# Splitting the next layer's modulation between the mixer and the second norm

### Which function is being tuned?

```python
mod = jnp.einsum('bd,ldm->lbm', jax.nn.silu(c), w_ada) + b_ada[:, None, :]
for l in range(DEPTH):
    shift1, scale1, gate1, shift2, scale2, gate2 = jnp.split(mod[l][:, None, :], 6, axis=-1)
    h = rms_norm(x, norm1_g[l]) * (1.0 + scale1) + shift1
    p = h @ w_in[l]
    y_rwkv = rwkv7_mixer(p[..., :RWKV_COLS], ...)
    y_ret = retention_mixer(p[..., RWKV_COLS:RWKV_COLS + RET_COLS])
    y_pool = pool_mixer(p[..., RWKV_COLS + RET_COLS:], ...)
    mixed = jnp.concatenate([y_rwkv, y_ret, y_pool], -1) @ w_out[l]
    x = x + gate1 * mixed
    h = rms_norm(x, norm2_g[l]) * (1.0 + scale2) + shift2
    y = moe_ffn(h, w_router[l], ...)      # 64 experts and a shared one
    x = x + gate2 * y
return rms_norm(x, final_g)
```

### What was edited?

Blocks 4 to 7 move in the ring from ahead of the output projection to behind it. In the kernel the first group of four matmul blocks goes away; blocks 0 and 1 now stand ahead of the triangular solve, 2 and 3 behind it, and 4 to 7 in the second norm in the place of `keep_busy`. The six matmuls that add the three copies move behind the router's logits, into another bank; ScalarE's copies move along. The sync engine's wait counts follow the new order.

```diff
-ITEMS += [("next", _m) for _m in range(8)] + [("out", _i) for _i in range(N_OUT)]
+ITEMS += [("next", _m) for _m in range(4)] + [("out", _i) for _i in range(N_OUT)]
+ITEMS += [("next", _m) for _m in range(4, 8)]
 ITEMS += [("shared", _i) for _i in range(3)]
...
# ScalarE
-                act.wait_ge(S["next_handed"], l * 8 + 5)
-                copy(nextr[0], bank[6][:, 0:T], "next_handed")
...
-                act.wait_ge(S["next_handed"], l * 8 + 7)
-                copy(nextr[1], bank[3][:, 0:T], "next_handed")
+                act.wait_ge(S["next_handed"], l * 8 + 5)
+                copy(nextr[0], bank[3][:, 0:T], "next_handed")
...
-                act.wait_ge(S["next_handed"], l * 8 + 9)
-                copy(nextr[2], bank[6][:, 0:T], "next_handed")
+                act.wait_ge(S["next_handed"], l * 8 + 7)
+                copy(nextr[1], bank[6][:, 0:T], "next_handed")
...
-                    if n == 0:
-                        act.wait_ge(S["next_handed"], l * 8 + 11)
-                        turned_sums(3, 0, 2, nextmod).then_inc(S["next_handed"], 1)
...
                 modulate(1)
+                act.wait_ge(S["next_handed"], l * 8 + 9)
+                copy(nextr[2], bank[1][:, 0:T], "next_handed")
                 act.wait_ge(S["logits_full"], 1)
...
                 copy(identR[:, :], K("ident"), "htok_copied")
+                act.wait_ge(S["next_handed"], l * 8 + 11)
+                turned_sums(4, T, 2, nextmod).then_inc(S["next_handed"], 1)
...
# TensorE
                 pe.wait_ge(S["kret_scaled"], 1)
-                next_rows(l, range(0, 4), 6)
...
-                next_rows(l, range(4, 6), 3)
+                next_rows(l, range(0, 2), 3)
                 level(0, False)
...
-                next_rows(l, range(6, 8), 6)
+                next_rows(l, range(2, 4), 6)
...
-                        for j in range(2):
-                            for r in range(3):
-                                last = mm(bank[3][:, P * j:P * j + P], nextr[r][:, j * P:j * P + P], K("ident"),
-                                          r == 0, r == 2)
-                        last.then_inc(S["next_handed"], 1)
...
-                keep_busy(1, 14)
+                next_rows(l, range(4, 8), 1)
                 for k in range(DC):
                     pe.wait_ge(S["h_ready"], DC + k + 1)
...
                 last.then_inc(S["logits_full"], 1)
+                pe.wait_ge(S["next_handed"], l * 8 + 10)
+                for j in range(2):
+                    for r in range(3):
+                        last = mm(bank[4][:, T + P * j:T + P * j + P], nextr[r][:, j * P:j * P + P], K("ident"),
+                                  r == 0, r == 2)
+                last.then_inc(S["next_handed"], 1)
```

More of the change, by code:

```diff
@@ L336, in _, with mods_ahead @@
             sp.dma_start(con[:, 2 * P:], consts[:, 2 * P:]).then_inc(S["consts_rest"], 16)
+            def mods_ahead(i):
+                return sum(kind == "mod" for kind, _ in ITEMS[:i])
             def load_item(l, i):
@@ L374, in _ @@
                         else:
-                            before = {"in": 0, "next": N_IN, "out": N_IN + 8, "shared": N_IN + 8 + N_OUT}[kind]
-                            sp.wait_ge(mix_used, l * N_PE + before + m + 1)
+                            sp.wait_ge(mix_used, l * N_PE + i - MIXRING - (N_MOD if kind != "in" else
+                                                                           mods_ahead(i - MIXRING)) + 1)
                             sp.sem_inc(S["sync_steps"], 1)
@@ L1027, in _ @@
                 for i in range(N_OUT):
-                    dve.wait_ge(mix_used, l * N_PE + N_IN + 8 + i + 1)
+                    dve.wait_ge(mix_used, l * N_PE + N_IN + 4 + i + 1)
                     for j in range(2):
@@ L1423, in level @@
                         if g == 3 and isinstance(lv, int) and lv == 0:
-                            pe.wait_ge(S["next_handed"], l * 8 + 8)
+                            pe.wait_ge(S["next_handed"], l * 8 + 6)
                             pe.sem_inc(S["sync_steps"], 1)
@@ L1478, in _ @@
                     if n == 0:
-                        pe.wait_ge(S["next_handed"], l * 8 + 10)
+                        pe.wait_ge(S["next_handed"], l * 8 + 8)
                         pe.sem_inc(S["sync_steps"], 1)
-                        for j in range(2):
-                            for r in range(3):
-                                last = mm(bank[3][:, P * j:P * j + P], nextr[r][:, j * P:j * P + P], K("ident"),
-                                          r == 0, r == 2)
-                        last.then_inc(S["next_handed"], 1)
                     pe.wait_ge(S["u_copied"], n + 1)
@@ L1551, in _ @@
                 pe.wait_ge(S["sel_ready"], 1)
+                pe.wait_ge(S["next_handed"], l * 8 + 12)
                 mm(bank[4][:, 0:NEXP], K("incl"), sel[:, 0, :])
```

### What does the profiler show before the change?

One profiled execution on the slowest core, in us unless ns is written; L12 is line 12 of the kernel. 1 busy time (PEld: TensorE's weight loads), 2 busy tenths in 40 slices (PEclk: granted clock), 3 DMA queues, 4 the chain that ended last, 5 costly groups with the idle time before them and its releaser, 6 DMA issues.

```text
span 1662.2 us, 28521 instructions
## 1 busy us (share of the span) xinstructions
PE 1606.9 (97%) x11760; PEld 1187.8 (71%) x11760; DVE 544.7 (33%) x1053; ACT 402.8 (24%) x763; POOL 16.9 (1%) x26
## 2 busy tenths in 40 slices
PE   3999999999999999999999999999999999999998
PEld 2887988666666667666568879886666666676665
DVE  6496655111111111111225866651111111111113
ACT  3032213222222222222121322132222222222222
POOL 0002000000000000000000020000000000000000
PEclk8999999999999999999999999999999999999998
DMA  9987013999999999995679961139999999999952
GB/s 382 376 295 271 6 46 110 380 417 418 417 417 418 419 417 418 416 408 222 235 259 331 319 235 45 52 112 381 417 418 417 417 418 418 418 417 416 405 221 102
DMA packets 128476, 528.01 MB, mean 318 GB/s; under 512 B 11351, under 2 KB 51229, under 8 KB 86813
## 3 DMA queue, kind: packets, MB, share of 16 engines
q1 hardware_dynamic: 124240, 525.41, 79.8%
q10 hardware_dynamic: 4172, 1.68, 0.4%
HBM read 526.00 MB, written 1.05 MB: 317 GB/s over the span
## 4 chain that ended last, share of the span: by engine, by line
PE 94%; DVE 2%; DMA 2%; ACT 1%; issue 0%; SPq 0%; PEld 0%; PEldq 0%; DVEq 0%
PE bank L1216 90%; PE bank L1219 4%; DMA scratch<-in_w_ada 1%; DMA ring<-in_we_up 1%; ACT scratch L495 1%; DVE hT L809 1%; DVE scratch L950 0%; DVE rstd L763 0%; DVE rstd L1199 0%; DVE scratch L989 0%; DVE hT L1206 0%; ACT hT L518 0%; DVE hT L788 0%; ACT scratch L612 0%; ACT rstd L498 0%
## 5 line engine op out<-in xcount | busy, mean ns | idle before, releaser
L1216 PE MATMUL bank<-scratch 128*64 128x256 f32 (+5 forms) x3864 | 488.6, 379 | 5.5 <-ACT scratch L495 4.8
L1216 PEld LDWEIGHTS bank<-scratch 128*64 128x64 f32 (+2 forms) x3864 | 310.2, 153 | 165.2 <-issue 79.6
L495 ACT COPY scratch<-bank 128x512 f32<-128x512 f32 (+3 forms) x341 | 184.7, 547 | 953.8 <-PE bank L1216 873.1
L1216 PE MATMUL bank<-ring,scratch 128*64 128x256 f32 (+1 forms) x2800 | 379.4, 426 | 5.0 <-DMA ring<-in_we_up 3.6
L1216 PEld LDWEIGHTS bank<-ring,scratch 128*64 128x64 f32 x2800 | 198.8, 138 | 165.7 <-issue 80.2
L1216 PE MATMUL bank<-hT,ring 128*128 128x256 f32 x1184 | 264.1, 384 | 5.6 <-ACT hT L518 5.6
L1216 PEld LDWEIGHTS bank<-hT,ring 128*128 128x128 f32 x1184 | 227.0, 193 | 37.8 <-issue 6.1
L1132 DVE SCALAR_TENSOR_TENSOR y_lower<-bank,scratch,y_upper 128x512 fp32r<-128x512 f32 x128 | 96.1, 751 | 329.4 <-ACT y_upper L685 329.4
L1122 DVE TENSOR_REDUCE scratch<-bank 64x1 f32<-64x2 f32 x64 | 9.7, 151 | 404.4 <-PE bank L1216 404.4
L1216 PE MATMUL bank<-onehots_turned,y_upper 128*128 128x256 f32 x512 | 130.2, 293 | 3.1 <-DVE y_lower L1132 3.1
L685 ACT ACTIVATE y_upper<-bank,scratch 128x512 fp32r<-128x512 f32 x128 | 87.9, 687 | 157.1 <-PE bank L1216 157.1
(11 more groups left out here) (207 smaller groups left out, 902.6 us busy)
## 6 DMA issues: line engine op xcount, KB each, us to landing
ring<-in_we_gate SPq DMA_DIRECT2D x70, 1024.0 KB, 9.9
ring<-in_we_up SPq DMA_DIRECT2D x70, 1024.0 KB, 14.0
ring<-in_we_down SPq DMA_DIRECT2D x70, 1024.0 KB, 11.7
scratch<-in_we_gate SPq DMA_DIRECT2D x64, 1024.0 KB, 10.2
scratch<-in_we_up SPq DMA_DIRECT2D x64, 1024.0 KB, 14.2
scratch<-in_we_down SPq DMA_DIRECT2D x64, 1024.0 KB, 12.6
ring<-in_w_ada SPq DMA_DIRECT2D x48, 1024.0 KB, 7.2
ring<-in_w_in SPq DMA_DIRECT2D x24, 1024.0 KB, 10.4
```

What stands on the lines that cost most here:

```text
L495: nc.scalar.copy(out_, in_).then_inc(S[told], 1)
L1216: return nc.tensor.matmul(out_, lhsT, rhs, start=start, stop=stop, **kw)
```

### How long did it take before?

| | |
|---|---|
| median of 3 runs | 1664.27 us (1663.8 to 1664.52) |
| profiled execution, own time | 1663.97 us |
| profiled execution, span | 1662.2 us |
| mean granted TensorE clock | 0.986 |
| TensorE matmul busy | 1606.9 us (97%) |
| share of the chain that ended last | PE 94%, DVE 2%, DMA 2%, ACT 1% |

### What happened to the run time?

The edit hardly moved the run time (-0.38%).

The changed kernel takes 1658.6 us (median of 11 runs, 1652.77 to 1659.85). The kernel before, run beside it, takes 1664.27 us (median of 11, 1661.29 to 1667.72). The ratio is 0.9962, with a 95% interval of 0.9951 to 0.9973: 0.38% faster. The profiled execution takes 1658.59 us, its span is 1656.8 us, and its mean granted clock is 0.985. TensorE is busy for 1600.4 us, 6.5 us less than before, chiefly because the idle matmuls, 3.29 us in each layer, are gone. The lines named here count 4 or 5 higher in the changed kernel (L1216 is now L1220, L1219 is L1223, L495 is L500).

What follows compares the result with a forecast made beforehand. TensorE was taken to bound the kernel from the retention stage to the experts; 2.6 us of work per layer, 5.2 us for two, with the open clock made about 6 us likeliest: 1658.3 us, range 1654.5 to 1662 us.

Steps and rivals of the forecast that it cites:

- clock term: Behind the second norm: even odds the first layer's loss, about 2.9 us, goes; less that the second layer gains one.
- Retention stage: Four blocks taken out, 3.66 us of TensorE; about 0.4 us of waiting for modv appears; about 3.3 us per layer won.
- The norm's gap: Second norm: four blocks at 3.66 us with their closing matmul just fit into 4.07 us, costing 0 to 0.2 us.
- The join (six matmuls that add the three copies) behind the logits: Behind the router's logits: the join has nothing to hide under and costs about 1.5 us per layer.
- The join's leaving the u stage: U stage: six matmuls (1.56 us) leave, baring a 0.57 us wait for ScalarE's copy of u; about 0.9 us won.
- Work in all: Both layers, without the clock: 3.3 + 0.9 - 1.5 - 0.1 is 2.6 us per layer, 5.2 us for two.
- Late weights: Second norm: blocks' later loading should arrive in time; in the adverse case a late block holds up logits some 2 us per layer.
- the other side: Both layers fall to 1.2 GHz behind the norm and a block is late: 3 + 3 + 4 us back, near 1669 us; slower 0.06.

### Why was the prediction right in its sum, and what its clock term missed?

The main cause of the gain is the work taken off the retention stage: four blocks of the next layer's modulation, 3.66 us of TensorE per layer, moved into the wait of the second norm, where 14 idle matmuls had stood. With the matmuls of four blocks put back into the retention stage the changed kernel takes 1664.98 us instead of 1658.6 us, which is the time before. Point by point:

- **Retention stage: 3.3 us per layer were forecast.** The starts show 3.42 us. The new wait for ScalarE's copies to `modv` came as foreseen, at 0.43 us.
- **The norm's gap: four blocks were to fit at a cost of 0 to 0.2 us.** They fit: the router's logits start 3.99 us after the first block, against 4.07 us after the first idle matmul. That the gap is then full is shown by two more blocks, with which the logits start after 5.64 us and the kernel takes 3.7 us longer, of which the trace places 2.5 us.
- **The join (six matmuls that add the three copies) behind the logits: 1.5 us with nothing to hide under.** It takes 1.39 us. With the join done three times the kernel takes 6.2 us more, of which the trace places 5.4 us.
- **The join's leaving the u stage (the matmuls behind the triangular solve that wait for ScalarE's copies of x and u): 0.9 us won.** This term was too large: the stage is 0.56 us shorter. The forecast had counted the wait of 0.57 us that becomes bare, but took the join at its listed length of 1.56 us. From start to start it took 1.39 us; the 12 instructions ahead of the wait now show their full 1.55 us instead of 1.39 us, and the 36 behind it take 0.11 us longer.
- **Work in all: 5.2 us were forecast, 5.34 us are shown.** The misses cancel: in each layer 0.34 us too much for the u stage, 0.41 us too little for the other three terms together.
- **Late weights** were the fear for the other side. Blocks 4 to 7 were in place: in the first layer the last of their four loads was issued at 249.84, such loads take 5.1 us to land, the first block is used at 258.32, and TensorE shows no wait ahead of them.
- **TensorE's granted clock: even odds for the first layer's loss to go, a little less than 1 us in the sum.** This step was incomplete. The loss went: with the gap full the clock held at 1.00 behind the norm in all 14 layers that were profiled (two in each of seven kernels), while the kernel before lost 3.2 us there in one layer of two. Filling the gap with three more idle matmuls alone, in the kernel before, brought 1661.11 us against 1664.42 us (ratio 0.9987, 0.9977 to 0.9997). What the forecast did not see is that the clock can also fall behind the u stage, a stage of short waits from which the join was taken. There the profiled run of the change lost about 3 us in each layer, and the kernel before in one layer of two. With idle matmuls in these waits the changed kernel takes 1652.49 us. In the two profiles the clock's gains and losses come to +0.35 us, a small loss where a gain of almost 1 us was forecast. So it is in part luck that the forecast of about 6 us met the measured 5.7 us: its clock term had found only one of its two sides.

Where the clock's part is settled and where not: that the loss behind the norm goes when the gap is filled, and the loss behind the u stage when its waits are, is shown by the two kernels to which nothing but idle matmuls was added there (1661.11 us against 1664.42 us, 1652.49 us against 1658.6 us). That the join's leaving made the second loss more frequent is only likely: with the join there the clock fell behind the stage in 2 of 4 layers, without it in 10 of 10, but filling its one wait alone gave 1657.12 us, 1.5 us less, with an interval that overlaps that of the change, and the clock still fell in both layers.

The Trainium skill (TensorE: Matmul & The Clock Gate, section "What's actually happening") says of this clock, which it gives two states of 1.2 and 2.4 GHz, that "the default state is throttled, and activity releases the throttle", and that the point at which it rises varies between runs. The traces agree on the two levels, 0.50 and 1.00. Where the clock fell behind the u stage, the same 30 instructions took from 4.62 to 5.43 us, so where it fell and rose varied from kernel to kernel and from layer to layer. The 35 runs of the kernel before, from 1660.45 to 1669.83 us, vary by more than one such loss; that the losses make this spread is not shown, since there is one trace of each kernel.

### What carries over to other kernels?

Where a busy engine has to wait for a short chain on the other engines, that wait is a place for work that is due later; measure it from start to start and move in no more than fits, here four blocks of 0.92 us in 4.07 us. A stage that loses work also loses its cover: look at the waits that become bare, and at the granted clock behind them as well as at their length. If no real work is at hand, idle matmuls in such waits can be worth more than the move itself: here 6.1 us on top of the move's 5.7 us.

### What did the runs show of the hardware that was not expected?

The granted clock fell behind waits that were each short. Ahead of the fall in the second layer of the changed kernel, behind the u stage, TensorE idled 0.57, 0.57, 0.36, 0.57 and 0.57 us within 11 us, and then ran at 0.50 from about 1047 to 1054 us; the 30 instructions behind the last wait took 4.91 us, and 3.11 us in the kernel before, where the clock held. A pair of idle matmuls in each of the four waits of 0.57 us, which ends 0.07 to 0.08 us ahead of the matmuls that had waited, kept it at 1.00 in both layers. The Trainium skill (TensorE: Matmul & The Clock Gate, section "A second HAM failure mode: psum-queue depth-cycling") tells of a kernel whose clock swings because TensorE idles briefly and often between groups of matmuls; the u stage here agrees, with no single wait over 0.57 us.

Matmuls that follow another engine can run faster when they come later: the 32 instructions of the router's logits, whose input ScalarE writes in eight steps over 4.04 us, took 4.10 us, and 3.68 us when two more blocks let them start 1.65 us later in the gap. The two blocks took 1.73 us more, and only 1.23 us of that reached the start of the join behind the logits.
